# A decoder trunk with x, y and small vectors stored features first, and PSUM banks taken from a list of free ones

**Trace summary.** How to read it: one execution, slowest core, us unless ns; L and a number is a source line. 1 busy time by engine, 2 the same in 40 slices (tenths; PEclk the granted TensorE clock), 3 DMA queues, 4 the chain that set the end, 5 groups by cost and what they waited for, 6 DMA issues and landing times.

```text
span 2899.9 us, 46582 instructions; the slowest of 8 cores (2881.9 to 2899.9 us)
## 1 busy us (share of the span) xinstructions
PE 2627.3 (91%) x16975; PEld 1545.4 (53%) x16975; DVE 1167.5 (40%) x2413; ACT 774.4 (27%) x1435; POOL 212.0 (7%) x273
## 2 busy tenths in 40 slices
PE   3688999998669999999899899999867999999997
PEld 2555555554545555555555555555444555555554
DVE  0654242424546523223177424242454552322335
ACT  2545101012321630110146510101332162011024
POOL 1110101010000000010100010101000000000000
PEclk7899999998889999999999999999988999999998
DMA  9875444352012433443501543425201241233202
GB/s 177 124 94 89 66 59 72 46 82 43 2 23 44 59 59 59 66 76 49 83 6 24 81 66 59 74 44 86 39 1 23 32 57 30 30 45 44 37 1 118
DMA packets 188182, 164.43 MB, mean 57 GB/s; under 512 B 5235, under 2 KB 149035, under 8 KB 187930
## 3 DMA queue, kind: packets, MB, share of 16 engines
q0 software_dynamic: 165200, 137.77, 33.1%
q1 hardware_dynamic: 22762, 23.67, 2.9%
HBM read 290.34 MB, written 10.67 MB: 104 GB/s over the span
## 4 chain that ended last, share of the span: by engine, by line
PE 81%; DVE 6%; DMA 5%; ACT 4%; issue 3%; SPq 1%; POOL 0%; DVEq 0%; ACTq 0%; POOLq 0%
PE ps L1119 21%; PE ps L1125 21%; PE ps L1137 20%; PE ps L1109 7%; PE ps L1061 5%; DVE wk L1495 2%; DMA wsl<-w_ada 2%; DMA xT<-xp 2%; PE ps L1097 2%; PE ps L960 2%; DMA wsl<-ffn_w_down 1%; DVE small L1473 1%; ACT arena L1251 1%; PE ps L931 1%; DVE tmp L1361 1%
## 5 line engine op out<-in xcount | busy, mean ns | idle before, releaser
L1119 PE MATMUL ps<-hT,wsl 128*128 128x512 bf16 (+3 forms) x3520 | 702.8, 342 | 13.5 <-ACT hT L1215 12.9
L1137 PE MATMUL ps<-wk,wsl 128*128 128x512 bf16 (+3 forms) x3520 | 650.1, 343 | 48.7 <-DMA wsl<-ffn_w_down 30.6
L1125 PE MATMUL ps<-hT,wsl 128*128 128x512 bf16 (+3 forms) x3520 | 694.0, 341 | 0.0
L1539 DVE TENSOR_TENSOR wk<-ps,sq 128x512 bf16<-128x512 f32 (+3 forms) x440 | 258.7, 588 | 969.3 <-PE ps L1125 916.1
L1260 ACT ACTIVATE sq<-ps 128x512 bf16<-128x512 f32 (+3 forms) x440 | 226.1, 514 | 1420.9 <-PE ps L1119 1402.2
L1376 DVE SCALAR_TENSOR_TENSOR xT<-ps,mod,xT 128x512 f32<-128x512 f32 (+2 forms) x640 | 409.5, 641 | 301.5 <-PE ps L1137 229.8
L1137 PEld LDWEIGHTS ps<-wk,wsl 128*128 128x128 bf16 x3520 | 345.6, 99 | 328.3 <-issue 67.1
L1119 PEld LDWEIGHTS ps<-hT,wsl 128*128 128x128 bf16 x3520 | 345.3, 99 | 292.7 <-issue 27.9
L1125 PEld LDWEIGHTS ps<-hT,wsl 128*128 128x128 bf16 x3520 | 347.6, 99 | 275.0 <-issue 5.0
L1109 PE MATMUL ps<-wk,wsl 128*128 128x512 bf16 (+3 forms) x1280 | 251.7, 340 | 1.0 <-DVE wk L1434 1.0
L1188 ACT ACTIVATE sq<-xT 128x512 bf16<-128x512 f32 (+3 forms) x360 | 188.5, 537 | 204.1 <-PE ps L960 123.3
(11 more groups left out here) (100 smaller groups left out, 1055.3 us busy)
## 6 DMA issues: line engine op xcount, KB each, us to landing
wsl<-w_ada POOLq DMA_DIRECT2D x96, 512.0 KB, 11.4
wsl<-ffn_w_gate POOLq DMA_DIRECT2D x44, 512.0 KB, 7.4
wsl<-ffn_w_up POOLq DMA_DIRECT2D x44, 512.0 KB, 8.9
wsl<-ffn_w_down POOLq DMA_DIRECT2D x44, 512.0 KB, 9.1
xT<-xp SPq DMA_DIRECT2D x16, 512.0 KB, 13.6
wsl<-gmlp_w_in POOLq DMA_DIRECT2D x16, 512.0 KB, 9.4
yp<-arena SPq DMA_DIRECT2D x16, 512.0 KB, 2.7
wsl<-pool_w_out POOLq DMA_DIRECT2D x8, 512.0 KB, 10.9
```

The lines of the kernel that those rows point to most:

```text
L1119: ins = pe.matmul(ps[:, pg, 0:n], wcols(("gate", i, t))[:, k, fc * 128:(fc + 1) * 128], hT[:, k, span(b)], start=k == 0, stop=k == 7)
L1125: ins = pe.matmul(ps[:, pu, 0:n], wcols(("up", i, t))[:, k, fc * 128:(fc + 1) * 128], hT[:, k, span(b)], start=k == 0, stop=k == 7)
L1137: ins = pe.matmul(ps[:, p, 0:n], wrows(tile)[:, kk % 2, oc * 128:(oc + 1) * 128], wk[:, kk, span(b)], start=kk == 0, stop=kk == nk - 1)
L1539: dve.tensor_tensor(out=wk[:, wc, span(b)], in0=ps[:, banks.place.get(("up", i, t, fc, b), 0), 0:n], in1=sq[:, sq_ring.place.get(("silu", ...
```

**Old kernel.**

- median time: 2898.26 us (lowest 2895.91)
- profiled execution: 2901.44 us, span 2899.9 us on core 2
- TensorE busy: 2627.3 us, 91%
- VectorE busy: 1167.5 us, 40%
- ScalarE busy: 774.4 us, 27%
- mean granted clock, core 2: 0.951
- cores: 2881.9 to 2899.9 us

**Computes.**

```python
def _run_group(x, c, pool_hist, ...):
    for i in range(4):
        sh1, sc1, g1, sh2, sc2, g2 = split(silu(c) @ w_ada[i] + b_ada[i], 6)
        h = rmsnorm(x, norm_mix[i]) * (1 + sc1) + sh1
        if i % 2 == 0:    # causal means over 2, 4, 8, 16 tokens, minus h; 4 groups of 256 features
            out = (grouped(pooled(h), pool_w_grp) * scale) @ pool_w_out
        else:             # u, v = h @ w_in; v normalised, mixed inside chunks of 128 tokens
            v = layernorm(v, ln_g, ln_b)
            out = (u * (tril(w_s) @ v + b_s)) @ w_out
        x = x + g1 * out
        h = rmsnorm(x, norm_ffn[i]) * (1 + sc2) + sh2
        x = x + g2 * ((silu(h @ w_gate) * (h @ w_up)) @ w_down)      # width 2816
    return rmsnorm(x, norm_final), pooling rows, v rows
```

**Patch.** Tensors in DRAM: x, y, the condition vectors and the small vectors are laid out features first (`xt`, `yt`, `cc`, `cols`), so they are copied straight to and from SBUF and all of their transposes on TensorE go, with the copies behind them. The three small outputs leave features first too. x comes as one DMA for each block, y leaves as four for each block; the first layer's pipeline loses the stage that fetched x. The PSUM banks are no ring any more: an owner holds its bank until the unit that reads it, and a new owner takes the bank (or pair) that has been free longest. In the v stage the matmuls of a tile are emitted before the statistics of the tile before. The three down tiles of the last group are loaded before the next mixer's tiles.

```diff
 class Ring:
     def take(self, owner, freed, n=1, keep=False):
-        p = self.next
-        while (n == 2 and p % 2) or p + n > self.n or any(p + q in self.kept for q in range(n)):
-            p = (p + 1) % self.n
-        self.next = (p + n) % self.n
+        fit = [p for p in range(0, self.n - n + 1, n) if not any(p + q in self.kept for q in range(n))]
+        p = min(fit, key=lambda p: max(self.since[p + q] for q in range(n)))
...
+                self.since[p + q] = self.turn
     def drop(self, owner):
-        self.kept.discard(self.place[owner])
+        self.turn += 1
+        for q in range(self.size[owner]):
+            self.kept.discard(self.place[owner] + q)
+            self.since[self.place[owner] + q] = self.turn
...
 # v_rows(i), one tile
-                if tb is not None:
-                    p.v_stats(i, tb)
-                yield
-                if tb is not None:
-                    p.v_norm(i, tb)
-                yield
                 if tt is not None:
                     p.v_rows(i, tt)
                     late.append(tt)
...
+                if tb is not None:
+                    p.v_stats(i, tb)
+                yield
+                if tb is not None:
+                    p.v_norm(i, tb)
                 yield
                 if tb is not None:
                     p.v_mix(i, tb)
                 yield
                 if tb is not None:
                     p.v_mixed(i, tb)
...
-        return each(lambda b: 5 * (tiles(b) + (b == order[-1])))(units)
+        return each(lambda b: 4 * (tiles(b) + (b == order[-1])))(units)
...
 # walk: first layer, and each later one
-            pipeline(n1 + [pool(i), later] + n2, i, (4, 5, 6, 7))
+            pipeline(n1[1:] + [pool(i), later] + n2, i, (3, 4, 5, 6))
...
+            for t in cfg.ffn_groups[-1]:
+                load(("down", i - 1, t))
             load(("grp", i, 0))
...
 # TensorE: every accumulation now has keep=True, and is dropped at its reader's unit
+        def out_add(i, b, oc):
+            banks.drop(("out", i, b, oc))
+        def v_norm(i, tt):
+            banks.drop(("v", i, tt))
...
-        def xload(tt):
-            for half in range(2):
-                p = bank(("xin", tt, half), (sg.xv_new if half else sg.xa_new, (tt,)))
-                for c in range(4):
-                    ins = pe.transpose(ps[:, p, c * 128:(c + 1) * 128], xT[:, 4 * half + c, cfg.cols(tt)], ident)
...
-        def final_turn(tt):
-            for c in range(8):
-                ins = pe.transpose(ps[0:npart, p + c // 4, (c % 4) * 128:(c % 4 + 1) * 128],
-                                   yT[b % 2][:, c, c0:c0 + npart], ident)
...
 # SyncE
         def start():
-            sync.dma_start(out=cstt[:, :], in_=cst[:, :])
-            sync.dma_start(out=R1[0:NS, :], in_=xs[:, :])
-            x_tiles(0)
-            sync.dma_start(out=R2[0:1 + NS, :], in_=cc[:, :])
-            x_tiles(1)
-            for name, nrows in segs:
...
+            sync.dma_start(out=ccs, in_=cc[:, :, :])
+            x_block(0)
+            sync.dma_start(out=colv[:, :], in_=cols[:, :])
+            x_block(1)
+            sync.dma_start(out=cstt[:, :], in_=cst[:, :])
...
+        def x_block(b):
+            sync.dma_start(out=xT[:, :, span(b)], in_=xt[:, :, span(b)]).then_inc(*sg.x_in[b].up(b, by=16))
...
+        def final_out(b, pair):
+            c = slice(2 * pair, 2 * pair + 2)
+            w.wait_ge(*sg.y_new.at(b, 2 * pair + 1))
+            sync.dma_start(out=yt[:, c, span(b)], in_=yT[b % 2][:, c, 0:blocks[b].n])
```

More of the change, by code:

```diff
@@ L76, in __init__ @@
         self.n = n
-        self.next = 0
+        self.turn = 0
+        self.since = [0] * n
         self.place = {}
+        self.size = {}
         self.owner = [None] * n
@@ L86, in take @@
             return self.place[owner]
-        p = self.next
-        while (n == 2 and p % 2) or p + n > self.n or any(p + q in self.kept for q in range(n)):
-            p = (p + 1) % self.n
-            assert p != self.next, "no buffer is free"
-        self.next = (p + n) % self.n
+        fit = [p for p in range(0, self.n - n + 1, n) if not any(p + q in self.kept for q in range(n))]
+        assert fit, "no buffer is free for %s beside %s" % (owner, [self.owner[q] for q in self.kept])
+        p = min(fit, key=lambda p: max(self.since[p + q] for q in range(n)))
         self.place[owner] = p
+        self.size[owner] = n
         before = []
+        self.turn += 1
         for q in range(n):
@@ L378, in units @@
                 yield
-        return each(lambda b: 4 * tiles(b) + (b == order[-1]))(units)
+        return each(lambda b: 4 * len(cfg.tiles(b)) + 3 * (b == order[0]) + (b == order[-1]))(units)
     def v_rows(i):
@@ L389, in units @@
                 tb = late.pop() if late else None
+                if tt == "s":
+                    plan.v_sample(i)
+                elif tt is not None:
+                    plan.v(i, tt)
+                if tt is not None:
+                    p.v_rows(i, tt)
+                    late.append(tt)
+                else:
+                    for t in range(4):
+                        free(("v", i, t))
                 if tb is not None:
@@ L395, in units @@
                 yield
[L396 to L406, removed]
                 if tb is not None:
@@ L490, in scaled @@
                 p.final_scale(b, c)
+                if c % 2:
+                    p.final_out(b, c // 2)
                 yield
[L493 to L500, removed]
+        return [(root(), 1, 0.0, 0.02), (scaled(), 8, 0.08, 1.0)]
     def later(b):
         return []
-    def at_once(units):
-        for unit in units:
-            pass
     plan.start()
@@ L514, in walk @@
     p.load_pmat()
-    at_once(fetch(0))
     p.condition()
     weave(norm_a((0, 0))(0))
-    p.columns()
     ada_pop(4)
-    at_once(fetch(1))
     weave(norm_a((0, 0))(1))
     ada_pop(4)
-    before = each(tiles, 0.0, 0.24)(fetch)
+    before = later
     for i in range(cfg.DEPTH):
@@ L639, in stats_before, with __init__ @@
         return (i if n >= 3 else i - 2, m - 1 if m else "s")
[L641 to L651, removed]
 class Signals:
-    def __init__(self, nc, stack, NTT):
+    def __init__(self, nc, stack, blocks):
         def new(name):
@@ L669, in __init__ @@
         self.slot_in = [new("slot_in%d" % s) for s in range(NSLOT)]
-        self.x_in = {tt: new("x_in_%s" % tt) for tt in ["s"] + list(range(NTT))}
+        self.x_in = [new("x_in%d" % b) for b in range(blocks)]
         self.hist_in = [new("hist_in%d" % q) for q in range(2)]
@@ L678, in __init__ @@
         self.out_v = new("out_v")
-        self.out_y = [new("out_y%d" % q) for q in range(3)]
+        self.out_y = [new("out_y%d" % q) for q in range(2)]
         self.cond_new = new("cond_new")
-        self.xa_new = new("xa_new")
         self.sq_new = new("sq_new")
@@ L779, in build_program @@
     ffn_w_down = din("ffn_w_down", [DEPTH, FF, D])
[L781 to L785, removed]
+    yt = dout("yt", [128, 8, TOK])
+    npp = dout("npp", [NPOOL, 128, 8, 16])
+    nps = dout("nps", [NPOOL, NS, PB - 1, D])
+    nsl = dout("nsl", [NPOOL, 128, 8, NS])
+    ncv = dout("ncv", [NG, 128, 8, NS])
     segs, cvoff, NCV = cv_layout(DEPTH)
-    NCVT = (NCV + 127) // 128
     st = ExitStack()
@@ L826, in build_program @@
     R3 = arena[:, 3168:3680]
-    stage = [R0, R1, R2]
+    ccs = R2[:, 0:8 * (1 + NS)].rearrange("p (c n) -> p c n", c=8)
     yT = [hT.rearrange("p c n -> p (c n)")[:, q * 8192:(q + 1) * 8192].bitcast(F32).rearrange(
@@ L872, in x_written @@
             return [sg.x_new.at(kind, c, b)]
[L873 to L876, removed]
+        return [sg.x_in[b].at(b)]
     def x_of_norm(key):
@@ L935, in ada_tile @@
                 banks.drop(("ada", i, m))
-        def xload(tt):
[L938 to L945, removed]
-                return
-            w.wait_ge(*sg.x_in[tt].at(tt))
-            for half in range(2):
-                p = bank(("xin", tt, half), (sg.xv_new if half else sg.xa_new, (tt,)))
-                for c in range(4):
-                    ins = pe.transpose(ps[:, p, c * 128:(c + 1) * 128], xT[:, 4 * half + c, cfg.cols(tt)], ident)
-                ins.then_inc(*sg.acc.up("xin", tt, half))
         def norm_sum(key, b, c):
@@ L967, in norm_rstd @@
             banks.drop(("norm", key, b))
-        def row_out(owner, src, ready):
-            p = bank(owner, (sg.row_new, owner), (sg.row_new, owner))
-            w.wait_ge(*ready)
-            for c in range(8):
-                ins = pe.transpose(ps[0:16, p + c // 4, (c % 4) * 128:(c % 4 + 1) * 128], src[:, c, :], ident)
-            ins.then_inc(*sg.acc.up(*owner))
         def pool_hist(i):
             p = bank(("hist", i), (sg.pl_new, (i, 3)))
+            w.wait_ge(*sg.cst_in.last())
             for t in range(2):
@@ L1008, in pool_z @@
                 if g % 2 == 0:
-                    p = bank(("z", i, tt, g // 2), (sg.zv_new if g else sg.za_new, (i, tt)))
```

(152 more changed lines are left out.)

162 lines of the change are left out of this document (34 added, 128 removed).

**Outcome.** Change in run time: -6.2%.

The changed kernel took 2719.24 us (median), 0.9385 of the kernel before, with a 95% interval of 0.9363 to 0.9408: 179 us less. The forecast was 2760. The times that follow are of executions in which no die of the chip was slowed.

A forecast was written before the change was run, and what follows sets the result against it. The prediction took TensorE to bound the kernel, 2627 us busy of 2900. Its terms, 65 + 20 + 28 + 25 = 138 us, took 2898 to 2760 us, with a range of 2705 to 2820 at 8 in 10.

The forecast's parts named there:

- this mechanism: Value stage: TensorE waits 77.9 us for ScalarE's copy of the tile before; holding pairs gains 65 us, clock included.
- The stronger rival: Value tiles wait for VectorE's mixing, head stays bound by weights; about 2845 us; within 2% had chance 0.06.
- VectorE's room: Value stage: VectorE has 11.7 us of work in 30 us, so it can follow.
- The layer boundaries: Down projection: waits of 30.6 us for weights and 14.9 us for ScalarE's copy; early requests gain 20 us.
- The head: Program start: waits for small vectors and x, transposes of x and one pipeline step go; most waits hid weights; 28 us.
- The end: Program end: 26.9 us of transposes and 8.4 us of waits for their input go; gain taken as 25 us.

**Why the prediction was nearly right, and where its sizes were off.**

**The main cause.** The largest part of the 179 us, 102 us, came from the gMLP value stages, because TensorE hardly waits there any more for a pair of PSUM banks (the memory that takes its sums) that ScalarE has still to copy out. The ring gave a value tile the pair of the tile just before it in 11 of 17 tiles per layer. The value matmuls waited 77.9 us for that copy in 22 waits, and the changed kernel has none of them. With the ring and the old order put back in the changed kernel, the waits were 78.6 us in 22 again and the time 2818 us instead of 2719, so those two edits together are worth 99 us.

The forecast named this mechanism and the ring's pair. It took 65 us for it, clock included, and the term was mis-sized: it was less than the waits themselves. Two things belong in it.

First, a wait costs more than itself here. The waits of about 5 us were followed by matmuls at a low clock. The kernel before, TensorE: six down matmuls, then twice one tile's 32 value matmuls (start, us, the idle time before it in brackets):

```profile
742.41 2.08 PE L1137 MATMUL ps<-wk,wsl 128*128 128x384 bf16 x6 [5.46 <-ACT arena L1251]
...
776.86 5.86 PE L1061 MATMUL ps<-wsl,hT 128*128 128x256 bf16 x32 [5.10 <-ACT arena L1251]
...
790.17 6.03 PE L1061 MATMUL ps<-wsl,hT 128*128 128x256 bf16 x32 [5.21 <-ACT arena L1251]
```

The changed kernel:

```profile
756.62 3.65 PE L960 MATMUL ps<-wsl,hT 128*128 128x256 bf16 x32 [1.69 <-DVE wk L1353]
...
761.54 3.66 PE L960 MATMUL ps<-wsl,hT 128*128 128x256 bf16 x32
```

The same 32 matmuls take 3.65 us at full clock and 5.9 to 6.0 after the wait. Over the program the group fell from 156.8 to 124.5 us busy, 32 us beside the 63 us of waits that went (77.9 less the 14.6 that VectorE now causes). The rest of these stages nearly closes the sum. Four waits of down matmuls for the same copy, 14.9 us, went too (the first line above is one), and so did 2.6 us at the matmuls of u; the mixing matmuls wait 12.5 us more, mostly for ScalarE's copies. That is 63.2 + 32.3 + 14.9 + 2.6 - 12.5 = 100.5 us on the profiled cores, of 102.4 in the medians. The windows show the clock too: 0.75 to 0.89 granted in the first 150 us of layer 1's stage before, 1.00 after, of which 1.00 is 2.4 GHz. The Trainium skill, "TensorE: Matmul & The Clock Gate", part "Part 1: The HAM clock gate (the "warmup" mystery)", says the array runs at 1.2 GHz when it has been idle and at 2.4 GHz when busy; these rows agree.

Second, the new order of the matmuls, to which the forecast gave no price of its own. With the list kept and only the order undone the kernel took 2762.7 us, and 29.8 us of the old wait came back in 6 waits. In the value stretches the layout is worth 14.4 us (565.0 to 550.6), list and loads on top of it 48.0 (to 502.6), and the value matmuls first 40.0 (to 462.6). The loads are 2.5 of the 48.0: with layout and loads changed, and the old ring and order, the stretches took 548.1. That list and order work together follows from the plan: an owner has to hold its pair while the next one chooses. The new order with the old ring was not run. All these waits go by whole banks. The Trainium skill, "PSUM — Partial Sum Buffer", section "PSUM bank collisions raise a hardware error ⚠️", asks for waits by bank and quadrant of the partitions and calls whole banks the simple version of it; no run here tried anything finer.

**The stronger rival.** It was feared that held banks would cut up the even-aligned pairs, so that value tiles would wait for VectorE instead. They do, but for 14.6 us in all. The forecast had taken VectorE's room from a stretch of 30 us with 11.7 us of work; the 30 us ahead of it had 17.3, and the changed kernel has 22 to 24 in each 30 us from 730 to 820 us, so the room was there but smaller than it looked.

**The layer boundaries.** The forecast took 20 us for two waits of the down matmuls, 30.6 us for weights and 14.9 us for ScalarE's copy, with the last three down tiles requested ahead of the next mixer's weights. Both waits are gone. The copy waits lay in the value stages and are counted there; the stretches between the layers gave 41.3 us by themselves. With the early request alone taken out the kernel took 2761.5 us, 42 more, and the down matmuls waited 35.5 us for weights in nine waits. This term was mis-sized: all of the waiting was recoverable, and the forecast gave no reason for its discount.

**The head.** The forecast took 28 us and got 5.8: this step failed. It had reckoned that the DMA engines were the limit early on, so that the waits for x and for the small vectors hid the weight stream, and that much agrees: after the change their share is 0.94 and 1.08 in the first two windows of 40 us, and TensorE waits 33.6 and 16.1 us for tiles of `w_ada`, the conditioning weights, and 20.8 us for the pooling history. Still, the first output projection started 18 us earlier (median 130.8 to 112.8; 14 in a second profile). Layer 0's last output projection came only 5.8 us earlier, so 12 us were given back in between. What failed is that only removals were counted, and not what SyncE's queue would do sooner. Before, this queue was held until 207 us by the wait for the transposed pooling rows. Without the transposes it runs on at 154 us and starts the copy of the pooling history to the outputs (two of 896 KB) and layer 1's mixing weights and biases (512 KB each). They share the DMA engines with the `w_ada` tile issued at 155.6 us, which TensorE needs next: 19.4 us to land, against 7.3 us for that tile before. With these transfers held until the first gate and up tile was done, the tile took 5.4 us and the kernel 2706 to 2710 us, against 2719.3 us on the same chip. The Trainium skill, "DMA: Bandwidth & Descriptors", section "🎯 Rules for kernel authors", says that DMAs issued from SyncE, ScalarE and GpSimd all run on the same 16 DMA engines and interleave; this pair of runs agrees. Even then the head is only 16.2 us shorter than before, and why the rest of the 28 us wasn't there is open: TensorE waits 20.8 us for the first load of the pooling history, which stands behind a 2 MB block of x in the same queue, and a run with that order changed wasn't made.

**The end.** The forecast took 25 us, and 30.7 came, from the layout alone (31.2 with nothing else changed). Here 26.9 us of transposes and 8.4 us of waits for their input had stood on TensorE. What is left is as the forecast had it: TensorE's down matmuls hold the stage until some 20 us before the end, and VectorE's adds and scalings the rest.

The terms were 65 + 20 + 28 + 25 = 138. They measured 102 + 41 + 6 + 31 = 180, in medians of the cores. One term was too high by 22 us and three too low by 64. The 102 holds the 14.9 us of copy waits that the forecast had under its 20. The total stayed in the range because the errors partly cancelled, which was luck.

**What to carry to other kernels.**

A rotating list of buffers isn't fair when its owners have different sizes and lifetimes: print which owner each new one waits for, and let it take the buffer that has been free longest, with the last user's still held while it chooses. Price a short, repeated wait on TensorE at the wait plus what the following matmuls lose at the low clock, here 32 us beside 78. When a wait is taken out of a queue, look at everything behind it in that queue, since it will start sooner beside whatever is urgent then.

**What was not expected of the hardware.**

The 32 value matmuls of 256 columns took 5.9 to 6.0 us after 5.1 to 5.2 us of idle time and 3.65 us with 1.7 us or none, so over 2 us were lost at each of these; over the program it was 32 us for 22 waits, 1.5 us each on average. A 512 KB weight tile took 19.4 us to land beside 2.8 MB issued in the 2 us around it (2 x 896 + 2 x 512 KB), and 5.4 us with those transfers held back.
